# Experts 2 to 31 of a mixture-of-experts stage taken in an order computed on the chip

### Which function is being tuned?

```python
top_vals, top_idx = lax.top_k(logits, TOP_K)                # 4 of 32 experts for each of 512 rows
gates = jax.nn.softmax(top_vals, axis=-1)
counts = jnp.bincount(flat_e, length=N_EXPERTS)             # rows of each expert, 64 on average
def expert_block(args):
    xb, e = args                                            # rows of one expert
    gu = xb @ w_gate_up[e] + b_gate_up[e]                   # 1024 -> 2048, f32
    gate = jnp.minimum(gu[:, 0::2], SWIGLU_LIMIT)
    up = jnp.clip(gu[:, 1::2], -SWIGLU_LIMIT, SWIGLU_LIMIT)
    act = gate * jax.nn.sigmoid(SWIGLU_ALPHA * gate) * (up + 1.0)
    return act @ w_down[e] + b_down[e]                      # 1024 -> 1024, f32
out = segment_sum(ys * row_w)                               # sum of the 4 results of each row
```

### What does the change do?

Experts 0 and 1 stay first. The other 30 are sorted on the chip by their counts, largest first, and places 0 to 14 and 15 to 29 of the sorted list are taken in turn: 0, 15, 1, 16, ..., 14, 29. The list holds expert numbers in SBUF, which SyncE and VectorE read into registers. The one-hot column of an expert that adds the bias is now a tile (`esel`, four in rotation). `slot_rows` on TensorE and the reading of its result on VectorE move behind pass 1, and the list of extra blocks, for experts above 128 rows, is made during expert 3. The core of the diff:

```diff
...
+            def order():
+                free, square = slice(FIXED, NE), ordcmp[:, 0:FREE, 0:FREE]
+                link(nc.vector.tensor_scalar(key[:], counts[:], float(-NE), float(NE * SEQ), ALU.mult, ALU.add))
+                link(nc.vector.tensor_tensor(key[:], key[:], iota[:, 0:NE], ALU.add))
+                link(nc.vector.tensor_tensor(square, across(key[:, free]), along(key[:, free]), ALU.is_lt))
+                link(nc.vector.tensor_reduce(place[:, free], square, AX.X, ALU.add))
+                link(nc.vector.tensor_scalar(upper[:, free], place[:, free], FREE // 2 - 0.5, float(1 - FREE),
+                                             ALU.is_gt, ALU.mult))
+                link(nc.vector.scalar_tensor_tensor(out=place[:, free], in0=place[:, free], scalar=2.0,
+                                                    in1=upper[:, free], op0=ALU.mult, op1=ALU.add))
+                link(nc.vector.tensor_tensor(square, across(place[:, free]), along(iota[:, 0:FREE]), ALU.is_equal))
+                link(nc.vector.tensor_tensor(square, square, across(key[:, free]), ALU.mult))
+                link(nc.vector.tensor_reduce(upper[:, free], square, AX.X, ALU.add))
+                nc.vector.tensor_scalar(more_sb[:, free], upper[0:1, free], NE * (SEQ - PAIR) - 0.5, None, ALU.is_lt)
+                nc.vector.tensor_scalar(most_sb[:, free], upper[0:1, free], NE * (SEQ - PAIR - QUAD) - 0.5, None, ALU.is_lt)
+                link(nc.vector.tensor_copy(item_e[:, free], upper[0:1, free]))
+                nc.vector.tensor_scalar(item_e[:, free], item_e[:, free], NE - 1, None, ALU.bitwise_and
+                                        ).then_inc(order_ready, 1)
+                dve.wait_ge(order_ready, 1)
+
+            def prepare(i):
+                e = dve.value_load(item_e[0:1, i:i + 1], min_val=0, max_val=NE - 1)
+                nc.vector.tensor_copy(esel[i % 4], ident3b[:, bass.ds(e, 1)].to_broadcast([3 * NE, PAIR]))
+                dve.wait_ge(sel_ready, i)
+                nc.vector.tensor_copy(rel[:], rank0[:, bass.ds(e * NT, NT)]).then_inc(sel_step, 1)
+                nc.vector.tensor_copy(info[:, :, 3:6], gate3[:, bass.ds(e * NT, NT), :])
+                dve.wait_ge(sel_step, i - FIXED + 1)
+                for t in range(NT):
+                    ins = nc.vector.tensor_scalar(sel[:, t, :], iota[:, 0:BLK], rel[:, t:t + 1], None, ALU.is_equal)
+                ins.then_inc(sel_ready, 1)
+
+            order()
+            prepare(2)
...
@@ SyncE: the loads @@
+                if n == FIXED * PARTS:
+                    sp.wait_ge(order_ready, 1)
+                if n >= FIXED * PARTS and n % PARTS == 0:
+                    e = sp.value_load(item_e[0:1, n // PARTS:n // PARTS + 1], min_val=0, max_val=NE - 1)
+                load(n, e if n >= FIXED * PARTS else None)
...
@@ VectorE: the loop over the experts @@
                 pair_act(i, 0)
-                if i + 2 < NE:
-                    dve.wait_ge(idx_done, i + 4)
-                    nc.vector.tensor_reduce(gate[(i + 2) % 4][:], slot_bank[0:BLK, 3:6], AX.X, ALU.add)
-                    read_idx(idx[(i + 2) % 4], i + 3)
...
                 pair_act(i, 1)
+                if i + 2 < NE:
+                    dve.wait_ge(idx_done, i + 4)
+                    nc.vector.tensor_reduce(gate[(i + 2) % 4][:], slot_bank[0:BLK, 3:6], AX.X, ALU.add)
+                    read_idx(idx[(i + 2) % 4], i + 3)
                 if i + 1 < NE:
                     read_xt(i + 1, (i + 1) % 2)
                 if i + 3 < NE:
-                    nc.vector.tensor_copy(info[:, :, 3:6], gate3[:, (i + 3) * NT:(i + 4) * NT, :])
-                    select(i + 3)
+                    prepare(i + 3)
+                if i == 3:
+                    list_extras()
...
@@ TensorE @@
             def onehot_of(i, n):
-                return ident3b[:, i:i + 1].to_broadcast([3 * NE, n]) if isinstance(i, int) else esel[:, 0:n]
+                return esel[i % 4 if isinstance(i, int) else 0][:, 0:n]
...
                 pair_gu(i, 0, x, range(KD))
-                next_slots()
                 when("more", lambda: quad_gu(i, 0, x))
                 when("most", lambda: quad_gu(i, 1, x))
                 pair_bias(i, 1)
...
                 pair_gu(i, 1, x, range(4, KD))
+                next_slots()
```

More of the change, by code:

```diff
@@ L34 @@
 NI = NE + NX
+FIXED = 2
+FREE = NE - FIXED
 FAR = 4096.0
@@ L106, in hybrid_layer @@
         ident3b = big[0:3 * NE, 8992:9008].bitcast(BF16)
-        esel = big[0:3 * NE, 9008:9040].bitcast(BF16)
+        esel = [big[0:3 * NE, 9008 + 32 * j:9040 + 32 * j].bitcast(BF16) for j in range(4)]
+        ordcmp = part(big[:, 6144:7168], NE, NE)
         itemcmp = part(big[:, 9216:9216 + NX * NE], NX, NE)
@@ L165, in hybrid_layer @@
         cxj = sb("cxj", [P, NX])
+        key = sb("key", [P, NE])
+        place = sb("place", [P, NE])
+        upper = sb("upper", [P, NE])
         rel = sb("rel", [P, NT])
@@ L240, in hybrid_layer @@
         items_ready = sem("items_ready")
+        order_ready = sem("order_ready")
         gexp_ready = sem("gexp_ready")
@@ L344, in load_part, with load @@
                 sp.dma_start(dst, src).then_inc(landed[place], 16)
-            def load(n):
-                load_part(n // PARTS, n % PARTS, n % SLOTS)
+            def load(n, e=None):
+                load_part(n // PARTS if e is None else e, n % PARTS, n % SLOTS)
             sp.wait_ge(proj_done, 20)
@@ L378, in _ @@
                     sp.wait_ge(down_free, 2 * i + j - 3)
-                load(n)
+                if n == FIXED * PARTS:
[3 more added lines that the diff above has]
+                load(n, e if n >= FIXED * PARTS else None)
             sp.wait_ge(items_ready, 1)
@@ L506, in _ @@
                 pause(0)
+                if i == 0:
+                    pool.wait_ge(order_ready, 1)
                 if i + 2 < NE:
@@ L718, in _ @@
             for i in range(NE):
+                if i == FIXED:
+                    act.wait_ge(order_ready, 1)
                 more = act.value_load(more_sb[0:1, i:i + 1], min_val=0, max_val=1)
@@ L1025, in _ @@
             nc.vector.tensor_copy(info[:, :, 3:6], gate3[:, 0:NT, :]).then_inc(info_ready, 1)
-            nc.vector.tensor_scalar(more_sb[:], counts[0:1, :], float(PAIR), None, ALU.is_gt)
-            nc.vector.tensor_scalar(most_sb[:], counts[0:1, :], float(PAIR + QUAD), None, ALU.is_gt).then_inc(count_ready, 1)
+            nc.vector.tensor_scalar(more_sb[:, 0:FIXED], counts[0:1, 0:FIXED], float(PAIR), None, ALU.is_gt)
+            nc.vector.tensor_scalar(most_sb[:, 0:FIXED], counts[0:1, 0:FIXED], float(PAIR + QUAD), None, ALU.is_gt
+                                    ).then_inc(count_ready, 1)
+            dve.wait_ge(bdown_ready, 1)
+            for i in range(FIXED):
+                nc.vector.tensor_copy(esel[i], ident3b[:, i:i + 1].to_broadcast([3 * NE, PAIR]))
             dve.wait_ge(idx_done, 2)
@@ L1036, in _ @@
             read_idx(idx[1], 2)
[L1037 to L1057, removed]
@@ L1058, in _, with across, along @@
-            nc.vector.tensor_copy(item_e[:], item_f[0:1, :]).then_inc(items_ready, 1)
-            dve.wait_ge(items_ready, 1)
+            def across(v):
+                return v.rearrange("p (a e) -> p a e", a=1).to_broadcast([P, FREE, FREE])
+            def along(v):
+                return v.rearrange("p (e a) -> p e a", a=1).to_broadcast([P, FREE, FREE])
+            def order():
[17 more added lines that the diff above has]
+                dve.wait_ge(order_ready, 1)
@@ new lines, in _, with list_extras @@
+            order()
+            prepare(2)
+            def list_extras():
+                link(nc.vector.tensor_scalar(extra[:], counts[:], float(BLK), None, ALU.is_gt))
+                for b in range(2, MAXBLK):
+                    link(nc.vector.scalar_tensor_tensor(out=extra[:], in0=counts[:], scalar=float(b * BLK), in1=extra[:],
+                                                        op0=ALU.is_gt, op1=ALU.add))
+                link(nc.vector.tensor_tensor_scan(out=cumx[:], data0=onesrow[:], data1=extra[:], initial=0.0,
+                                                  op0=ALU.mult, op1=ALU.add))
+                nc.vector.tensor_copy(n_items_sb[:, 1:2], cumx[0:1, NE - 1:NE])
+                nc.vector.tensor_scalar(n_items_sb[:, 0:1], cumx[0:1, NE - 1:NE], float(NE), None, ALU.add)
+                cum_b = cumx[:].rearrange("p (a e) -> p a e", a=1).to_broadcast([P, NX, NE])
+                ext_b = extra[:].rearrange("p (a e) -> p a e", a=1).to_broadcast([P, NX, NE])
+                j_b = iota[:, 0:NX].rearrange("p (j a) -> p j a", a=1).to_broadcast([P, NX, NE])
+                link(nc.vector.tensor_tensor(itemcmp, cum_b, j_b, ALU.is_le))
+                link(nc.vector.tensor_tensor(itemcmp2, itemcmp, ext_b, ALU.mult))
+                link(nc.vector.tensor_reduce(item_f[:, NE:NI], itemcmp, AX.X, ALU.add))
```

(12 more changed lines are left out.)

### What did one profiled run look like?

One profiled execution on the slowest core, in us unless ns is written; L12 is line 12 of the kernel. 1 busy time (PEld: TensorE's weight loads), 2 busy tenths in 40 slices (PEclk: granted clock), 3 DMA queues, 4 the chain that ended last, 5 costly groups with the idle time before them and its releaser, 6 DMA issues.

```text
span 1438.8 us, 18292 instructions
## 1 busy us (share of the span) xinstructions
PE 1311.8 (91%) x6926; PEld 520.0 (36%) x6926; DVE 456.1 (32%) x1217; ACT 261.2 (18%) x598; POOL 135.2 (9%) x182
## 2 busy tenths in 40 slices
PE   7999998988899999999989998997898988997893
PEld 4445545545233333333323332332232322332231
DVE  2024446536432231323322232321132322321232
ACT  2034444421011110101101011100010100110012
POOL 1000000045010100100101001010000110010000
PEclk9999998999899999999999999999999998998997
DMA  8131111045799999999999999999999999999973
GB/s 294 58 118 59 59 59 59 1 173 215 278 400 398 408 417 380 395 403 401 398 404 404 396 397 393 409 394 404 401 390 402 407 398 377 384 398 400 409 317 124
DMA packets 57271, 452.63 MB, mean 315 GB/s; under 512 B 10088, under 2 KB 10088, under 8 KB 24144
## 3 DMA queue, kind: packets, MB, share of 16 engines
q1 hardware_dynamic: 47360, 424.88, 72.9%
q0 software_dynamic: 6176, 16.79, 4.9%
q10 hardware_dynamic: 3600, 9.07, 1.7%
HBM read 438.24 MB, written 16.79 MB: 316 GB/s over the span
## 4 chain that ended last, share of the span: by engine, by line
PE 70%; DMA 25%; DVE 2%; ACT 1%; issue 1%; POOLq 0%; ACTq 0%; SPq 0%; DVEq 0%
PE bank L1406 23%; DMA ring<-in_w_gate_up_dram 23%; PE bank L1453 9%; PE bank L1430 8%; PE bank L1206 8%; PE bank L1288 4%; PE bank L1203 4%; PE bank L1468 4%; PE bank L1366 2%; PE bank L1226 1%; PE bank L1263 1%; PE bank L1245 1%; PE bank L1396 1%; PE bank L1436 1%; DMA h_rows<-ring 1%
## 5 line engine op out<-in xcount | busy, mean ns | idle before, releaser
L1406 PE MATMUL bank<-ring,big 128*64 128x512 f32 x2048 | 489.9, 623 | 63.3 <-DMA ring<-in_w_gate_up_dram 60.5
L1406 PEld LDWEIGHTS bank<-ring,big 128*64 128x64 f32 x2048 | 146.2, 141 | 342.8 <-issue 249.1
L1453 PE MATMUL bank<-ring,big 128*64 128x512 f32 x1024 | 236.3, 597 | 0.1
L1067 DVE TENSOR_SCALAR big<-bank 128x256 f32<-128x256 f32 x64 | 27.2, 424 | 376.6 <-PE bank L1406 376.6
L1453 PEld LDWEIGHTS bank<-ring,big 128*64 128x64 f32 x1024 | 69.3, 136 | 131.3 <-issue 124.7
L1430 PE MATMUL bank<-ring,big 128*32 128x512 f32 x1024 | 114.8, 601 | 0.0
L1206 PE MATMUL bank<-ring 128*128 128x512 f32 x256 | 112.3, 596 | 0.0
L691 ACT ACTIVATE big<-big 128x256 f32<-128x256 f32 x64 | 26.6, 416 | 367.8 <-DVE big L1067 367.8
L451 POOL TENSOR_TENSOR pausing<-onesrow 1x1 f32<-1x1 f32 x65 | 12.7, 196 | 848.9 <-PE bank L1366 572.0
L1103 DVE TENSOR_SCALAR big<-bank,gate 64x512 f32<-64x512 f32 x32 | 24.1, 752 | 189.8 <-PE bank L1453 189.8
L699 ACT COPY big<-bank 128x256 f32<-128x256 f32 x64 | 24.2, 377 | 283.8 <-PE bank L1436 283.8
(11 more groups left out here) (182 smaller groups left out, 1061.9 us busy)
## 6 DMA issues: line engine op xcount, KB each, us to landing
ring<-in_w_gate_up_dram SPq DMA_DIRECT2D x128, 2048.0 KB, 27.1
ring<-in_w_down_dram SPq DMA_DIRECT2D x64, 2048.0 KB, 25.2
ring<-in_w_in_dram SPq DMA_DIRECT2D x6, 2048.0 KB, 14.1
ring<-in_w_out_dram SPq DMA_DIRECT2D x2, 2048.0 KB, 8.2
ring<-in_x_dram SPq DMA_DIRECT2D x4, 512.0 KB, 5.7
ring<-negc_rows ACTq DMA_DIRECT2D x1, 2048.0 KB, 7.1
h_rows<-ring ACTq DMA_DIRECT2D x4, 512.0 KB, 4.2
acc_rows<-ring ACTq DMA_DIRECT2D x4, 512.0 KB, 10.4
```

What stands on the lines that cost most here:

```text
L1406: last = nc.tensor.matmul(sc_bank[p][h * PAIR:(h + 1) * PAIR, :], x[:, k, 0:PAIR], w[:, k % 2, q * 512:(q + 1) * 512], start=False, stop=( ...
L1453: last = nc.tensor.matmul(down_bank[half * PAIR:(half + 1) * PAIR, :], actT[:, q // 2, jj, (q % 2) * PAIR:(q % 2 + 1) * PAIR], w[:, q % 2, ...
```

### What were the times without the change?

| | |
|---|---|
| median of 3 runs | 1441.48 us (1440.89 to 1443.23) |
| the profiled execution: its own time, its span | 1440.61 us, 1438.8 us |
| mean granted TensorE clock | 0.958 |
| TensorE busy | 1311.8 us, 91% of the span |
| VectorE, ScalarE, GpSimd busy | 456.1, 261.2, 135.2 us |
| moved by DMA | 452.63 MB, mean 315 GB/s |
| chain that ended last | PE 70%, DMA 25%, of which gate and up loads 23% |
| a gate and up piece, issue to landing | 27.1 us, median of 128 |

### What happened to the run time?

Run time stayed within half a per cent, down by 0.41%.

The changed kernel takes 1436.37 us (median of 8 runs, 1434.84 to 1439.22), against 1441.83 us for the kernel before (8 runs, 1440.89 to 1445.06). The ratio is 0.9959, with a 95% interval of 0.9949 to 0.9969: 5.5 us less, where 24 were forecast. The profiled execution took 1438.05 us, with a span of 1436.2 us; it is a single execution, like that of the kernel before, and the two spans differ by only 2.6 us.

What follows compares the result with a forecast made beforehand. The prediction took weight loading to bound the expert stage. Removing 9 us of load idleness and 15 us of tail, 24 us together with the added work hidden, gave 1417.5 us, 1409 to 1431 in 8 of 10 cases.

Steps and rivals of the forecast that it cites:

- the loads bound the expert stage and not TensorE: Expert stage: an alternating pair of experts needs 59.0 us on TensorE but 65.4 us of loads, so loading sets the pace.
- 15 us for the end: End of the expert stage: with the last three experts light, TensorE's 21 us tail after loading shrinks to about 6 us.
- 9 us for idle load time: Expert stage: a light expert behind each heavy one removes most of the load queues' roughly 12 us of idleness, taken as 9.
- about 12 us of idleness: Load queues over 980 us: share 1.00 against 1.01 to 1.02 when saturated, idle where heavy experts follow each other.
- The 21 us: End of the kernel before: loading ends about 1393 but TensorE works until 1414.6, being behind with the heavy expert before last.
- The 6 us: End in the new order: TensorE waits for the last piece, then only its 16 matmuls and their wait remain, about 6 us.
- the sorting and the register loads would be hidden: Added work: some 8 us of VectorE ordering during the first expert and register loads per expert, all said to have slack.
- 32.7 us of loads for an expert: Expert stage: 31.5 us to load an expert's 12.6 MB at 399 GB/s, estimated 32.7 with its gathers and scatters.

### Why the prediction missed

The forecast was 1417.5 us (1409 to 1431) for a measured 1436.37. The kernel before took 1441.83. The direction of the forecast, and its reading that the loads bound the expert stage and not TensorE, held. Two terms were wrong, 15 us for the end and 9 us for idle load time; together they promised 24 us where 5.5 came. The main cause: the new order leaves the pace of the loads as it was, and only the work that follows TensorE's last wait gets shorter, from 54.1 to 49.0 us. (A heavy expert is one with more than 64 rows, a light one has at most 64; pass 0 and pass 1 are the two passes over an expert's gate and up weights.)

**What the gain is.** All of it is the end of the expert stage. Before, the last expert but one is heavy; TensorE waits for its last gate and up piece until 1360.48 us and then works 54.1 us without waiting. With light experts last, it waits once more, for the last expert's gate and up piece, 31.5 us of loads after the wait for the piece six places earlier, and then needs 17.5 us. 54.1 - 49.0 = 5.1 us, against 5.5 measured. (The two profiled executions differ by only 2.6 us, as the wait for the piece six places earlier happened to end 3.6 us later in the profile after: 1364.05 against 1360.48. The order isn't the reason: with the changed kernel put back to the old order that wait ended at 1363.91, and in the kernel with two experts exchanged at 1363.60. Single executions of a kernel differ by as much: the changed one ran from 1434.84 to 1439.22 us.) The kernel before with only experts 28 and 30 exchanged, fixed when the program is built, shows it: 1435.46 us, as good as the changed kernel. The full alternating order fixed in the same way took 1435.66. The traces agree on the size: from the landing of the last gate and up piece of the last expert but one to TensorE's last matmul are 54.2 and 55.0 us in the two kernels with the old order, and 49.0, 48.8 and 49.1 in the changed kernel, the one with two experts exchanged and the one with the fixed alternating order.

**The 9 us of idle load time.** The prediction took stretches of 20 us with a DMA share (the mean busy share of the 16 DMA engines) of 0.88 or 0.92, where heavy experts follow each other, for load time that alternation would win back. Its sum of about 12 us of idleness came from a share that is given in steps of 0.01, each of which is 9.8 us of the 980. Alternation won none: the rate from 400 to 1380 us was 398 GB/s after and 399 before. That there was none to be won is shown by the old order with the work on rows 64 and up left out in 31 experts: TensorE was busy 342 us of 420 and not 404, its waits for weights rose from 60.5 to 163.6 us, the rate stayed at 400 GB/s, and the kernel took 1438.29 us, no less than with the light end alone.

Why a dip in the share need not be lost load time can be read from the trace's semaphore records. A piece raises its semaphore 16 times, and its landing is the last of these. Below, per kernel: the time from one expert's last piece to the next, by the last of the 16, as the mean over 25 experts (6 to 30 in the order run); and the mean distance between the first and the last of the 16, over pieces 40 to 189 of the 192.

```
kernel                                last to last   first to last of the 16
before                                33.26 us       11.8 us
changed                               33.34          13.7
two experts exchanged                 33.37          12.4
full order, fixed                     33.33          13.5
changed, in the old order             33.31          12.3
rows 64 and up left out               33.36          18.7
heavy experts in a row                33.78           7.9
16 rows gathered and scattered        30.80           8.1
```

In the six kernels that gather all rows and have no long run of heavy experts the last of the 16 comes 12 to 19 us behind the first in the mean. Where the share of the kernel before read 0.88, at 1200 to 1220 us, the first increments of two following experts' last pieces were 40.8 us apart, and the last ones 31.4: the increments that had come early were held up, and the latest, which decides when a piece has landed, lost nothing against the mean of 33.3. The Trainium skill, in "DMA: Bandwidth & Descriptors", section "Why a DMA increments its semaphore by 16 and not by 1", says that a DMA runs on up to 16 engines that finish independently, each with an increment of its own; the trace agrees, with spreads of up to 19.2 us in the kernel before. That the latest engine is the one that binds is inferred from these records. It wasn't tried by itself, and the records don't name the engine.

**The 15 us of the end.** The step was: loading ends about 1393, TensorE 21 us later; with light experts last only 16 matmuls and the wait for the last piece, about 6 us, remain. The 21 us were wrong. By the semaphore records the last piece of the kernel before landed 41.2 us after the piece that TensorE waited for until 1360.48, that is at 1401.6 and not at 1393, and TensorE ended 13.0 us later. The first of that piece's 16 increments came at 1390.5: the share of 0.67 from 1380 us on goes with early increments running out, and not with the end of loading. The 6 us came near by luck: in the changed kernel TensorE ended 6.5 us after the last landing at 1406.5, but not because it waited for it. The wait that decides the end is for the last gate and up piece. Only once that has been through pass 0 can pass 1 and the down projection begin; from the end of the wait to the last matmul are 17.5 us, in which the two down pieces land without TensorE waiting for them. The term was 15 us and measured 5 to 6.

**What held.** The prediction held that the sorting and the register loads would be hidden. The ordering on VectorE took 7.1 us beside TensorE's first expert, and the changed kernel with its list overwritten by the old order took 1441.96 us, the ratio to the kernel before being 1.0003. The forecast of 32.7 us of loads for an expert was near the 33.3 of the records. Heavy experts take 35.4 us of TensorE and light ones 23.7, as read.

**Where order does matter.** With 14 heavy experts in a row, places 2 to 15, TensorE sets the pace for longer than the nine pieces of the ring can cover: from 500 to 920 us it never waited, the rate fell to 375 GB/s, and the kernel took 1459.05 us. The old order was never that bad: it has at most two heavy experts in a row, and by the last increments the loads went on at their pace through them.

### What carries over to other kernels?

Reordering work can't beat a stream of loads that is never short of slots. So first find out whether the stream is ever short: compare its rate with that of a stretch where the consumer waits (398 to 400 GB/s here), and don't go by a share near 1. What remains is the end: look for the last wait in the chain before and in the chain as it would be, and compare all that follows each, and put light work last. If that is the whole gain, one exchange fixed at build time, or two light items kept back, serves as well as a full sort, as long as which items are light is known.

### What did the runs show of the hardware?

- The gathers and scatter-adds take more from the weight loads than their bytes: cutting every one of them to 16 rows, from 16.79 to 4.48 MB in the software queue or by 2.7% of the 452.6 MB, took 67.4 us off 1435.66, 4.7%. The rate rose from 398 to 416 GB/s; 52.6 us of the gain are the queue's own packet time, and the same packets of the weights took 1037.1 us and not 1049.4. The Trainium skill, in "DMA: Bandwidth & Descriptors", section "Latency and other measured facts", says that two of the 16 engines are usually slower than the rest and puts it down, as a best guess, to contention from software-made descriptors. By that guess the spread between the first and the last of a piece's 16 increments would shrink with the rows, and it does, from 13.5 to 8.1 us. But the queue was also less deep, as a gate and up piece landed 22.4 us after its issue and not 26.9, and the next point shows that the spread goes with the depth too. The two weren't taken apart, so this stays open.
- The spread of a piece's 16 increments was larger where more pieces were queued. In the kernel with heavy experts in a row it was 1.4 to 2.7 us for the last pieces of the experts at places 8 to 16, where TensorE holds the slots and a piece landed 15.0 us after its issue (median). With the work on rows 64 and up left out it was 18.7 us in the mean, and a piece landed after 34.3.
- From 500 to 920 us a DMA share of 0.97 came with 375 GB/s (heavy experts in a row), and one of 1.01 with 398 (all rows) and with 416 (16 rows gathered and scattered).
